# Weight slabs laid out in HBM in another order of rows

### What does this kernel compute?

```python
mod = (silu(c) @ w_mod[l] + b_mod[l]).reshape(bsz, 6, d)      # shift1, scale1, gate1, shift2, scale2, gate2
h = modulate(rmsnorm(x, g_mix[l]), shift1, scale1)
z = h @ w_in[l]
u_a, v_a, x_b, bg_c, cg_c, h_c, gate_logits = split_cols(z)
y_a = gmlp_branch(gelu(u_a), gelu(v_a), ...) @ w_pa[l]
y_b = pool_branch(x_b, pool_w[l], pool_scale[l]) @ w_pb[l]
y_c = conv_branch(bg_c, cg_c, h_c, conv_w[l]) @ w_pc[l]
g = sigmoid(gate_logits).reshape(bsz, seq, 3, d)
merged = g[:, :, 0] * y_a + g[:, :, 1] * y_b + g[:, :, 2] * y_c
x = x + gate1 * (merged @ w_o[l])
h = modulate(rmsnorm(x, g_ffn[l]), shift2, scale2)
a, b = split(h @ w_13[l])
x = x + gate2 * ((silu(a) * b) @ w_2[l])
return rmsnorm(x, g_final)
```

### What does the change do?

The host permutes the 128 rows of every slab: what was row p = 8e + j (e from 0 to 15, j from 0 to 7) now lies at row 16j + e. The DMA of a slab reads through a three-dimensional source pattern in which e is the outermost dimension, so that partition 8e + j gets what it got before. The destination, the sizes, the waits and the order of the slabs are as they were. The inputs `early`, `late` and `row` are not permuted.

```diff
+ENGINES = 16
...
-                sp.dma_start(raw[:, n % RING, k % KS * NB:(k % KS + rows) * NB], src).then_inc(s_land[n % RING], 16)
+                to = raw[:, n % RING, k % KS * NB:(k % KS + rows) * NB]
+                sp.dma_start(to, src.rearrange("(j e) w -> e j w", e=ENGINES))\
+                    .then_inc(s_land[n % RING], 16)
...
+    def swept(a):
+
+        a = a.reshape(*a.shape[:-2], ENGINES, P // ENGINES, a.shape[-1])
+        return laid(np.swapaxes(a, -3, -2)).reshape(*a.shape[:-3], P, a.shape[-1])
...
+    shared = {name: swept(a) for name, a in shared.items()}
```

### Where does the old version spend its time?

How to read it: one execution, slowest core, us unless ns; L and a number is a source line. 1 busy time by engine, 2 the same in 40 slices (tenths; PEclk the granted TensorE clock), 3 DMA queues, 4 the chain that set the end, 5 groups by cost and what they waited for, 6 DMA issues and landing times.

```text
span 303.7 us, 2681 instructions; the slowest of 8 cores (301.5 to 303.7 us)
## 1 busy us (share of the span) xinstructions
PE 219.4 (72%) x870; PEld 149.2 (49%) x870; DVE 225.4 (74%) x316; ACT 149.0 (49%) x194; POOL 18.5 (6%) x29
## 2 busy tenths in 40 slices
PE   4140096697978928589986539459999989869783
PEld 1130043255353626478765428347877656536452
DVE  0668626647286678787877699799999988788875
ACT  3000335060330625447985523927998877877620
POOL 2010101000012010020003000300000000010000
PEclk9999999599895985758999958759999999999999
DMA  7999999999999999999999999999999999999941
GB/s 182 286 346 340 334 343 337 345 333 331 344 343 341 330 356 332 339 325 353 336 338 336 327 323 344 333 340 340 334 343 338 340 332 333 338 319 330 282 193 35
DMA packets 14848, 97.00 MB, mean 319 GB/s; under 512 B 1649, under 2 KB 1905, under 8 KB 4210
## 3 DMA queue, kind: packets, MB, share of 16 engines
q1 hardware_dynamic: 14832, 96.82, 95.2%
q10 hardware_dynamic: 2, 0.01, 0.0%
HBM read 96.56 MB, written 0.26 MB: 319 GB/s over the span
## 4 chain that ended last, share of the span: by engine, by line
DMA 39%; PE 23%; DVE 20%; issue 13%; SPq 2%; ACT 2%; POOL 1%; POOLq 0%; DVEq 0%; ACTq 0%
DMA raw<-in_w_in 29%; DVE w_lo L501 13%; PE bank L763 12%; DMA raw<-in_w 10%; PE bank L727 6%; PE bank L788 4%; DVE raw L464 2%; SPq L295 2%; ACT w_hi L377 1%; POOL rstd L332 1%; DVE part L576 1%; PE bank L821 1%; DVE hidden L591 0%; ACT L404 0%; DVE h_hl L507 0%
## 5 line engine op out<-in xcount | busy, mean ns | idle before, releaser
L501 DVE TENSOR_TENSOR w_lo<-raw,w_hi 128x1024 fp32r<-128x1024 f32 x117 | 140.4, 1230 | 43.5 <-ACT w_hi L377 42.8
L377 ACT ACTIVATE w_hi<-raw 128x1024 fp32r<-128x1024 f32 x117 | 120.2, 1053 | 81.2 <-DMA raw<-in_w_in 58.4
L763 PE MATMUL bank<-w_hi,h_hl 128*128 128x512 f32 x168 | 77.9, 463 | 26.2 <-DVE w_lo L501 22.9
L763 PE MATMUL bank<-w_lo,h_hl 128*128 128x512 f32 x168 | 72.0, 428 | 0.0
L464 DVE SCALAR_TENSOR_TENSOR raw<-raw,c_act 128x1024 f32<-128x1024 f32 x48 | 57.3, 1236 | 12.2 <-DMA raw<-in_w_mod 12.0
L763 PEld LDWEIGHTS bank<-w_hi,h_hl 128*128 128x128 f32 x168 | 35.1, 209 | 46.4 <-issue 21.7
L727 PE MATMUL bank<-raw,h 128*128 128x512 f32 x64 | 36.9, 741 | 24.7 <-DMA raw<-in_w_in 24.7
L763 PEld LDWEIGHTS bank<-w_lo,h_hl 128*128 128x128 f32 x168 | 35.4, 211 | 6.1 <-issue 0.2
L727 PEld LDWEIGHTS bank<-raw,h 128*128 128x128 f32 x64 | 15.1, 243 | 44.6 <-issue 39.3
L788 PEld LDWEIGHTS bank<-stack,halves 128*128 128x128 f32 x232 | 31.7, 201 | 4.7 <-ACT halves L393 2.4
L788 PE MATMUL bank<-stack,halves 128*128 128x64 f32 x232 | 31.0, 280 | 0.8 <-ACT halves L393 0.7
(11 more groups left out here) (109 smaller groups left out, 124.0 us busy)
## 6 DMA issues: line engine op xcount, KB each, us to landing
raw<-in_w SPq DMA_DIRECT2D x27, 1024.0 KB, 25.0
raw<-in_w_in SPq DMA_DIRECT2D x24, 1024.0 KB, 30.5
raw<-in_w_mod SPq DMA_DIRECT2D x22, 1024.0 KB, 28.4
raw<-in_w_p SPq DMA_DIRECT2D x6, 1024.0 KB, 30.9
raw<-in_w SPq DMA_DIRECT2D x12, 512.0 KB, 21.2
raw<-in_w_o SPq DMA_DIRECT2D x4, 1024.0 KB, 27.7
raw<-in_w_mod SPq DMA_DIRECT2D x4, 512.0 KB, 15.6
early<-in_early SPq DMA_DIRECT2D x1, 721.0 KB, 12.3
```

The source lines that it names most:

```text
L377: nc.scalar.activation(w_hi[:, (p - 1) % SPLIT_RING, 0:rows * NB], weight("split", b, k, rows), ACT.Copy)\
L501: nc.vector.tensor_tensor(w_lo[:, at_i, 0:rows * NB], weight("split", b, k, rows), w_hi[:, at_i, 0:rows * NB].bitcast(fp32), ALU.subtract) ...
L763: ins = nc.tensor.matmul(total[b % 2][:, :], stationary(b, k0 + k), w[:, at_i, k * NB:(k + 1) * NB], start=i == 0 and k == 0 and w is w_hi ...
```

### How long did it take before?

| | before |
|---|---|
| time, median of 3 runs | 303.45 us (303.42 to 303.5) |
| the profiled execution's own time | 305.47 us |
| its span, slowest core (6) | 303.7 us |
| spans of the 8 cores | 301.5 to 303.7 us |
| mean granted clock of TensorE, per core | 0.868 to 0.915 of full speed |
| DMA, mean over the span | 319 GB/s, 97.00 MB, 14848 packets |
| VectorE, TensorE, ScalarE busy | 225.4, 219.4, 149.0 us |
| slab of 1 MB, median from issue to landing | 25.0 to 30.9 us |

### What did the forecast say?

The prediction took the stream of weights, at 338 GB/s, to bound the kernel. A 0.3% gain in rate from neighbouring reads gave 303.45 - 0.8 = 302.7 us, with a range of 298.5 to 306.5 us.

### Faster or slower?

Change in run time: +37.1%.

| | before | after |
|---|---|---|
| time, median | 303.44 us (303.26 to 303.5, 4 runs) | 424.34 us (413.44 to 444.35, 4 runs) |
| ratio after / before | | 1.371, 95% interval 1.365 to 1.377 |
| the profiled execution's own time | 305.47 us | 413.44 us |
| its span, slowest core | 303.7 us (core 6) | 411.7 us (core 4) |
| spans of the 8 cores | 301.5 to 303.7 us | 403.0 to 411.7 us |

The account below looks back on a forecast made before the run.

Parts of the forecast that it names:

- What bounds the kernel: Whole kernel: the stream of weights bounds it, 96.82 MB between 7 and 287 us; 1% of the rate is worth about 2.8 us.
- compute could follow a faster one: Compute engines: they can follow a stream 1.5% faster, since 74% is their highest share.
- What the change moves: Slab loads: only the order in which the 16 engines read HBM moves; no byte, compute instruction or wait is added or removed.
- likeliest case: Slab stream: neighbouring reads gain 0.3% of the rate, 0.8 us, giving 302.7 us; faster by over 0.2% had chance 0.42.
- The way to the other side: All slab loads: the new source pattern costs 1.5%, 280 us of stream become 284.2, time 307.7 us; slower had chance 0.28.

### Why was the prediction wrong?

The prediction was 302.7 us, in a range of 298.5 to 306.5 us; measured were 424.34 us, against 303.44 us before.

**What bounds the kernel: right.** It said that the stream of weights bounds the kernel and that the rate moves the end almost one for one. After the change 82% of the chain of waits is DMA. Before, the same line had only 39%, as TensorE and VectorE held much of the chain while the DMA engines stayed full:

```profile
DMA 39%; PE 23%; DVE 20%; issue 13%; SPq 2%; ACT 2%; POOL 1%; POOLq 0%; DVEq 0%; ACTq 0%
```

A slower stream could thus move the end at once; that compute could follow a faster one, no run tried. From 20 to 240 us core 4 drew 221 GB/s where the kernel before drew 338: 48.6 MB, which at 338 take 144 us, so 76 of the 108 us by which the span grew arose there. The rest came later, while the rate rose from 230 to some 300 GB/s.

**What the change moves: the half that mattered was priced as if it were nothing.** The change has two halves, the order of the rows in HBM and the source pattern with 16 outermost. The prediction took the change for one of the order in HBM, and its likeliest case was a gain of 0.3% from neighbouring reads. With the old order put back (and a padding row after every 8) under a source that still had three dimensions and 16 outermost, the kernel took 425.17 us at the median of five runs and 409.22 us at the least, against 307.34 us of the kernel before beside it. So neither the neighbouring rows nor the jumps of 128 KB made the main part of the loss, and no gain from neighbouring reads was seen.

**The way to the other side: rightly named, and sized wrong by more than twentyfold.** The failed step is this term: "the source now has three dimensions, each engine jumps 128 KB from row to row, and the rows of one engine may fall on other partitions than before; if that costs all slabs the 1.5% that w_2's pitch costs". The 1.5% was meant as a price of pitch in HBM, from loads whose source keeps 128 outermost; it says nothing on the write side. It was also misread: in the stretch of 246 to 260 us, at 333 GB/s, it was mostly the last slabs of w_13 that landed, and the first slab of w_2 had landed in full only at 258 us. In the stretch where the whole slabs of w_2 landed, core 6 drew 326 GB/s, 3.6% under the 338:

```profile
258.00:272.00 14.00, 11.31 (x46) 7.03 (x44) 11.03 (x14) 10.75 (x15) 1.22 (x1) 1.00 0.98 326
```

At 3.6% of 280 us the term would have been some 10 us by estimate, still far too little. Measured, the whole change costs 121 us by the medians instead of the term's 4.2, and the source pattern alone, with the old order in HBM put back, 102 us by the fastest run of that test. The range ended at 306.5 us, so it did not even hold the 307.7 us that the prediction worked out for this case.

**The main cause.** The source pattern with 16 outermost halves the speed of the DMA engines while they go in step: the median 8 KB packet took about 615 ns instead of 309, and the stream fell from 338 to 221 GB/s. A pattern of three dimensions with 128 outermost, in 4 KB packets, took 312.8 us, so the number of dimensions is not it. That being in step is the matter was seen directly. Three small loads, put behind the fifth slab, that set groups of four engines apart, about half a slab from one to the next, lifted the very same stream from some 221 GB/s to 306 to 324 GB/s on the eight cores from 30 to 100 us. Small loads twice as large ahead of the first slab set four engines nearly a whole slab from the next four and left the other eight together; the stream stayed at 225 to 240 GB/s, though the landings of a slab lay 7.1 to 8.9 us apart. So being far apart is not enough. That it is the place within a slab which has to differ fits both runs.

This is what collisions on the way into SBUF look like. A factor of two, which goes when partners are half of 8 rows apart and not when they are near to 8 apart, fits engines that write 8 neighbouring partitions each and go together from their first four to their second four. The Trainium skill (SBUF — State Buffer, Door 1: The DMA port swizzle) has 16 ports, each for two groups of four partitions 32 apart. By that page, engines whose blocks of 8 begin 32 partitions apart would share a port at every step. The Trainium skill (DMA: Bandwidth & Descriptors, The descriptor swizzle) states that in a plain 128-partition transfer each engine writes one port of its own, in partitions such as 0 to 3 and 32 to 35. By that page, the kernel before had the assignment without collisions, and 338 against 221 GB/s agrees. No record here names the engine or the port of a packet, so both the assignment and the collision at a port are inferred, not shown. Loading partitions 32 to 95 in one DMA, with 0 to 31 and 96 to 127 beside it, was faster than two halves (419.94 against 440.52 us), as the ports would have it, but the 335 to 385 us worked out from them for engines in step were missed. That pair does not settle it.

**The late rise.** The changed kernel itself reached 313 GB/s from 320 to 360 us on core 4. It rose in the middle of w_13, between slabs that are loaded alike. The 16 landings of one slab lay 0.3 us apart there at first, 1.8 us at 180 to 280 us (most of them still within 0.5 us) and 3.4 us at 337 us: the engines drift out of step. The width alone does not give the rate, since on other cores it was 0.3 to 2.5 us from the start, at 220 to 229 GB/s. How the drift comes about was not tried.

### What carries over to other kernels?

A source pattern decides not only what an engine reads but, as the runs suggest, also where it writes: in these runs 128 outermost ran at 329 to 338 GB/s and 16 outermost at 221, so keep the 128 partitions outermost on both sides of a load, and if rows must lie in another order, let the host order them so that the load stays plain. When a stream is slower at the same packets and the same DMA share, look at the time of one packet and at how it changes over the run. Here the flat plateau went with packets that nearly all took twice the shortest time, while the faster stream before was a mix of fast and slow packets. And a price taken from a neighbouring row holds only for the side of the transfer that the row varies.

### What was unexpected of the hardware?

- Rows of 64 KB in one stretch per engine, or 8 KB rows with the 16 engines side by side: 227 to 250 against 221 to 229 GB/s under the same source pattern, a small difference beside the 337 to 339 of the kernel before.
- In the kernel before, two thirds of the 8 KB packets took under 330 ns and the rest waited longer, with a mean near 390; the rate is 338 GB/s per core with all eight streaming. In the first three quarters of the changed kernel's packets, about one in 300 on core 4, and on no core more than one in 45, was that fast.
- Packets of 4 KB in place of 8 KB went with a stream 3% slower at most (329 against 338 GB/s, in one run).
- 0.8 MB of extra loads at the right moment sped a slow stream up by some 40%, from about 221 to between 306 and 324 GB/s.
